# Padding of x not transferred: groups of 64 tokens by indirect gathers, blocks paired across the cores

**Profile.** How to read it: one execution, slowest core, us unless ns; L and a number is a source line. 1 busy time by engine, 2 the same in 40 slices (tenths; PEclk the granted TensorE clock), 3 DMA queues, 4 the chain that set the end, 5 groups by cost and what they waited for, 6 DMA issues and landing times.

```text
span 429.7 us, 9019 instructions; the slowest of 8 cores (426.3 to 429.7 us)
## 1 busy us (share of the span) xinstructions
PE 368.7 (86%) x3856; PEld 252.8 (59%) x3856; DVE 166.5 (39%) x418; ACT 107.4 (25%) x217; POOL 70.5 (16%) x83
## 2 busy tenths in 40 slices
PE   5999999999998999764756672887989999999993
PEld 5877777778557668611223251766866767666630
DVE  3748452225342133010302550894724434343411
ACT  2223004000253010000001212466653333333310
POOL 0003000000000000000100265213224444444000
PEclk8899999999999999967666886799899999999999
DMA  7999999999999999999999999999999999999991
GB/s 236 319 349 348 361 340 345 348 346 343 349 340 345 332 338 352 345 342 352 334 345 345 313 350 323 341 345 336 338 339 341 330 341 339 329 329 340 331 318 58
DMA packets 16526, 141.75 MB, mean 330 GB/s; under 512 B 3153, under 2 KB 3699, under 8 KB 4343
## 3 DMA queue, kind: packets, MB, share of 16 engines
q1 hardware_dynamic: 6718, 82.23, 55.6%
q0 software_dynamic: 9472, 57.80, 39.9%
q10 hardware_dynamic: 296, 1.14, 0.8%
HBM read 150.21 MB, written 0.26 MB: 350 GB/s over the span
## 4 chain that ended last, share of the span: by engine, by line
PE 65%; DMA 23%; DVE 6%; ACT 2%; another core or an unknown queue 1%; issue 1%; SPq 0%; DVEq 0%; POOLq 0%; ACTq 0%
PE ps L668 17%; DMA ring<-in_weights 17%; PE ps L1006 12%; PE ps L655 6%; DMA ring<-in_v_tab,swapped 6%; PE ps L1018 6%; PE ps L1101 4%; PE ps L909 4%; PE ps L887 3%; PE ps L1027 2%; PE ps L812 1%; PE ps L802 1%; DVE first L1515 1%; PE ps L692 1%
## 5 line engine op out<-in xcount | busy, mean ns | idle before, releaser
L668 PE MATMUL ps<-xg,ring 128*128 128x256 f32 x320 | 74.1, 392 | 3.7 <-DMA ring<-in_weights 3.7
L668 PEld LDWEIGHTS ps<-xg,ring 128*128 128x128 f32 x320 | 61.8, 196 | 15.8 <-DMA ring<-in_weights 4.1
L1006 PEld LDWEIGHTS ps<-consts,ring 128*128 128x128 f32 x480 | 56.3, 149 | 24.1 <-issue 16.3
L1006 PE MATMUL ps<-consts,ring 128*128 128x128 f32 x480 | 65.5, 291 | 4.8 <-ACT conv L596 2.8
L655 PE MATMUL ps<-ring,uq 128*32 128x256 f32 x256 | 22.9, 520 | 13.3 <-DMA ring<-in_weights 12.5
L596 ACT ACTIVATE vx<-ps 128x512 f32<-128x512 f32 x44 | 24.8, 600 | 29.8 <-PE ps L1006 27.0
L451 POOL DMA_INDIRECT ring<-in_u_tab,wanted x26 | 25.7, 989 | 39.4 <-PE ps L1006 18.7
L1101 PE MATMUL ps<-ring,vx 128*32 128x512 f32 x224 | 29.3, 603 | 2.4 <-DMA ring<-in_v_tab,swapped 2.4
L430 POOL IOTA rs_row<- 128x128 f32 x1 | 0.2, 233 | 169.0 <-DVE uq L1452 169.0
L596 ACT ACTIVATE conv<-ps 128x512 f32<-128x512 f32 x42 | 23.7, 600 | 16.7 <-PE ps L1006 16.4
L1577 DVE COPY conv<-ps 128x512 f32<-128x512 f32 x22 | 15.2, 692 | 31.2 <-PE ps L1006 30.0
(11 more groups left out here) (334 smaller groups left out, 443.2 us busy)
## 6 DMA issues: line engine op xcount, KB each, us to landing
ring<-in_weights SPq DMA_DIRECT2D x37, 2048.0 KB, 32.7
ring<-in_x_t SPq DMA_DIRECT2D x4, 512.0 KB, 9.4
ring<-in_weights SPq DMA_DIRECT2D x2, 1024.0 KB, 11.5
conv<-in_subkeys ACTq DMA_DIRECT2D x1, 1024.0 KB, 14.5
ring<-in_u_tab,wanted POOLq DMA_INDIRECT x26
ring<-in_v_tab,swapped POOLq DMA_INDIRECT x21
hops<-uq POOLq DMA_DIRECT2D x8, 32.0 KB, 9.9
out<-vx SPq DMA_DIRECT2D x2, 128.0 KB, 1.8
```

The lines of the kernel that those rows point to most:

```text
L668: last = pe.matmul(ps[:, m % 2, 0:W], slab(n)[:, c * P:(c + 1) * P], xg[:, c, :], start=(c == 0), stop=(c == NC - 1))
L1006: last = pe.transpose(ps[:, turn_bank(4 * at + q), i * P:(i + 1) * P], row(m)[:, c * P:(c + 1) * P], ident)
```

**Starting point.**

| what | value |
|---|---|
| median of 3 runs | 432.63 us (431.54 to 435.49) |
| profiled execution, its own time | 431.51 us |
| its span, slowest core (core 1) | 429.7 us |
| TensorE busy | 368.7 us (86% of the span) |
| VectorE busy | 166.5 us (39%) |
| moved by core 1's DMA engines | 141.75 MB, mean 330 GB/s |
| a pair of slabs (2 MB), issue to landing, median of 37 | 32.7 us |
| a quarter of x (512 KB), issue to landing, median of 4 | 9.4 us |
| a half pair (1 MB), issue to landing, median of 2 | 11.5 us |

**Reference program.**

```python
hn = rms_norm(x, attn_norm)
q, k, v, z, xbc, dt_raw = split(hn @ w_in)
att = rms_norm(moba_attention(q, k, v, rel_bias))        # causal over the 256 tokens
xbc = silu(causal_dwconv(xbc, conv_w, conv_b))
y = rms_norm(ssd(xs, dt, a, b_ssm, c_ssm, d_skip) * silu(z))
x = x + concat([att, y]) @ w_out
x = x + peer_ffn(rms_norm(x), wq, subkeys, u_tab, v_tab) # 128 expert rows per token
out = rms_norm(x, final_norm)
```

**Patch.** The window of x is laid out by age, as four groups of 64 tokens (512 KB each), the newest last. The newest group is one plain transfer and the first large one of the queue. The other three are zeroed in SBUF by VectorE and GpSimd and then gathered by GpSimd with three indirect DMAs, whose list of 128 row numbers per group comes in a small input; a group that is all padding has numbers out of bounds, so nothing is transferred for it. Blocks 0 and 1 leave out three groups, 2 and 3 two, 4 and 5 one, 6 and 7 none. The pairs of slabs after the first two slabs are issued only when the first slab has landed. Cores 0 to 7 compute blocks 0, 7, 1, 6, 2, 5, 3, 4. Gains and squares go by groups, the first product waits for all four, the sum of squares is one reduction per group into one row and one product with ones, and `keep_busy` makes 28 products in place of 13.

```diff
@@ -25,6 +25,7 @@
 U32 = mybir.dt.uint32
 
 CORES = 8
+BLOCK_OF_CORE = (0, 7, 1, 6, 2, 5, 3, 4)
 P = 128
 D = 2048
 W = 256
@@ -68,6 +69,10 @@
 XBC_TILES = 12
 G1, GMIX, CONVW, CONVB, DTB, ALOG, DSK, VALID = 0, 16, 32, 80, 92, 108, 124, 140
 SMALLS = 142
+AGE, AGES = 64, W // 64
+SKIPPABLE = AGES - 1
+AWAY = SKIPPABLE * P
+AGE_ORDER = [SKIPPABLE, *range(SKIPPABLE)]
 
 IDENT, FLIP, CUM, EYE, FUTURE, PAIR, IOTA = 0, 128, 256, 640, 672, 704, 768
 CONSTS = 784
@@ -132,7 +137,7 @@
             row_slots.append(slot)
             row_before.append(before)
             held.append((slot, m))
-        xt = ring[:, RING - 2:RING, :].rearrange("p a (c s) -> p (a c) s", s=W)
+        xt = ring[:, RING - 2:RING, :].rearrange("p a (b c s) -> p (a b) c s", c=NC, s=AGE)
 
 
         xg = sb("xg", [P, NC, W])
@@ -270,7 +276,9 @@
         ps = ctx.enter_context(nc.psum_tensor("ps", [P, 8, 512], F32))
 
 
-        x_landed = [sem(f"x_landed{n}") for n in range(4)]
+        x_landed = [sem(f"x_landed{n}") for n in range(AGES)]
+        ages_landed = sem("ages_landed")
+        age_cleared = [sem(f"age_cleared{n}") for n in range(SKIPPABLE)]
         smalls_landed = sem("smalls_landed")
         offsets_ready, consts_ready = sem("offsets_ready"), sem("consts_ready")
         wdt_landed = sem("wdt_landed")
@@ -379,24 +387,25 @@
 
         @block.sync
         def _(sp):
+            sp.dma_start(ages[:, :], x_rows).then_inc(ages_landed, 16)
+            newest = xt[:, AGES - 1, :, :].rearrange("p c s -> p (c s)")
+            sp.dma_start(newest, x_t[AGES - 1]).then_inc(x_landed[AGES - 1], 16)
             for n in range(2):
-
-                for k in ((0,), (1, 2, 3))[n]:
-                    quarter = xt[:, 4 * k:4 * k + 4, :].rearrange("p c s -> p (c s)")
-                    sp.dma_start(quarter, in_partitions(x_t[k])).then_inc(x_landed[k], 16)
                 alone = weights[0, n * (P // 2):(n + 1) * (P // 2), :].rearrange("p (b d) -> (p b) d", b=2)
                 sp.dma_start(slab(n), in_partitions(alone)).then_inc((first_landed, pair_landed[0])[n], 16)
             sp.dma_start(wdt[:, :, :], w_dt).then_inc(wdt_landed, 16)
             sp.dma_start(relb[0:BUCKETS, :], rel_bias).then_inc(rel_landed, 16)
             sp.dma_start(sel[:, :], selectors).then_inc(rel_landed, 16)
             for n in range(1, PAIRS):
+                if n == 1:
+                    sp.wait_ge(first_landed, 16)
                 if n == 3:
                     sp.dma_start(kmask, key_mask).then_inc(mask_landed, 16)
                 if n == HELD - 1:
 
                     sp.wait_ge(x_own_ready, 1)
-                    sp.wait_ge(xg_ready, 4)
-                    sp.wait_ge(sq_ready, 4)
+                    sp.wait_ge(xg_ready, AGES)
+                    sp.wait_ge(sq_ready, AGES)
                 if n >= HELD:
                     sp.wait_ge(slab_used, 2 * (n - HELD) + 2)
                 at = 2 * (n % HELD)
@@ -417,6 +426,16 @@
                       allow_small_or_imprecise_dtypes=True).then_inc(offsets_ready, 1)
             pool.iota(const(IOTA, TOP), [[1, TOP]], base=0, channel_multiplier=0, allow_small_or_imprecise_dtypes=True) \
                 .then_inc(offsets_ready, 1)
+
+            pool.memset(xt[:, SKIPPABLE - 1, :, :], 0.0).then_inc(age_cleared[SKIPPABLE - 1], 1)
+            pool.wait_ge(ages_landed, 16)
+            for n in range(SKIPPABLE):
+                pool.wait_ge(age_cleared[n], 1)
+                pool.indirect_dma_start(
+                    out=xt[:, n, :, :].rearrange("p c s -> p (c s)"), out_offset=None,
+                    in_=x_t.rearrange("a p d -> (a p) d"),
+                    in_offset=bass.IndirectOffsetOnAxis(ap=ages[:, n:n + 1], axis=0), bounds_check=AWAY - 1,
+                    oob_is_err=False).then_inc(x_landed[n], 16)
 
             pool.wait_ge(row_staged, 1)
             for h in range(HEADS):
@@ -485,9 +504,9 @@
                 loads[0] += 1
 
             load_table(ACT.Sqrt)
-            for n in range(4):
+            for n in AGE_ORDER:
                 act.wait_ge(x_landed[n], 16)
-                act.activation(sq[:, 4 * n:4 * n + 4, :], xt[:, 4 * n:4 * n + 4, :], ACT.Square).then_inc(sq_ready, 1)
+                act.activation(sq[:, :, n * AGE:(n + 1) * AGE], xt[:, n, :, :], ACT.Square).then_inc(sq_ready, 1)
             root(var_row[:, :], rs_row[:, :])
             act.wait_ge(dt_parts, 1)
             act.activation(dt_sum, ps[:, 5, W:2 * W], ACT.Copy).then_inc(dt_copied, 1)
@@ -663,8 +682,8 @@
                 if m >= 2:
                     pe.wait_ge(u_ready, m - 1)
                 for c in range(NC):
-                    if m == 0 and c % 4 == 0:
-                        pe.wait_ge(xg_ready, c // 4 + 1)
+                    if m == 0 and c == 0:
+                        pe.wait_ge(xg_ready, AGES)
                     last = pe.matmul(ps[:, m % 2, 0:W], slab(n)[:, c * P:(c + 1) * P], xg[:, c, :],
                                      start=(c == 0), stop=(c == NC - 1))
                 last.then_inc(slab_used, 1)
@@ -708,9 +727,7 @@
                 if m == 1:
 
                     pe.wait_ge(sq_summed, 1)
-                    for c in range(2):
-                        last = pe.matmul(ps[:, 2, 0:W], ones[:, :], sq[:, c, :], start=(c == 0), stop=(c == 1))
-                    last.then_inc(ssq_ready, 1)
+                    pe.matmul(ps[:, 2, 0:W], ones[:, :], tmp_row[:, :], start=True, stop=True).then_inc(ssq_ready, 1)
 
                     pe.wait_ge(rel_landed, 32)
                     pe.wait_ge(rel_ready, 1)
@@ -726,7 +743,7 @@
                     pe.wait_ge(consts_ready, 1)
                     for i in range(4):
                         for j in range(J):
-                            last = pe.matmul(ps[j * TO:(j + 1) * TO, 3, i * P:(i + 1) * P], xt[:, 4 * j + i, OWN:W], ident,
+                            last = pe.matmul(ps[j * TO:(j + 1) * TO, 3, i * P:(i + 1) * P], xt[:, AGES - 1, 4 * j + i, AGE - TO:AGE], ident,
                                              start=True, stop=True)
                     last.then_inc(x_own_ready, 1)
 
@@ -786,7 +803,7 @@
 
 
             pe.wait_ge(ones_ready, 1)
-            keep_busy(13)
+            keep_busy(28)
             for what, k in FIRST:
                 {"xb": xb, "q": queries, "z": output_gates, "c": c_half}[what](k)
                 if what == "xb":
@@ -1204,6 +1221,8 @@
             dve.memset(eps[:, :], EPS)
             dve.memset(ones[:, :], 1.0).then_inc(ones_ready, 1)
             dve.memset(ps[:, 5, W:2 * W], 0.0).then_inc(dt_cleared, 1)
+            for n in range(SKIPPABLE - 1):
+                dve.memset(xt[:, n, :, :], 0.0).then_inc(age_cleared[n], 1)
             dve.memset(relb[BUCKETS:BUCKETS + 1, :], -BIG).then_inc(rel_ready, 1)
 
             def make_consts():
@@ -1233,17 +1252,20 @@
             make_consts()
 
             dve.wait_ge(smalls_landed, 16)
-            for n in range(4):
+            for n in AGE_ORDER:
                 dve.wait_ge(x_landed[n], 16)
-                dve.tensor_tensor(xg[:, 4 * n:4 * n + 4, :], xt[:, 4 * n:4 * n + 4, :],
-                                  smalls[:, G1 + 4 * n:G1 + 4 * n + 4].unsqueeze(2).broadcast_to([P, 4, W]),
+                dve.tensor_tensor(xg[:, :, n * AGE:(n + 1) * AGE], xt[:, n, :, :],
+                                  smalls[:, G1:G1 + NC].unsqueeze(2).broadcast_to([P, NC, AGE]),
                                   ALU.mult).then_inc(xg_ready, 1)
 
-            for c in range(2, NC, 2):
-                dve.wait_ge(sq_ready, c // 4 + 1)
-                ins = dve.tensor_tensor(sq[:, 0:2, :], sq[:, 0:2, :], sq[:, c:c + 2, :], ALU.add)
-                if c < NC - 2:
-                    link(ins)
+            for at, n in enumerate(AGE_ORDER):
+                dve.wait_ge(sq_ready, at + 1)
+                if at == SKIPPABLE:
+                    settle()
+                ins = dve.tensor_reduce(tmp_row[:, n * AGE:(n + 1) * AGE],
+                                        sq[:, :, n * AGE:(n + 1) * AGE].rearrange("p c s -> p s c"), AX_X, ALU.add)
+                if at < SKIPPABLE:
+                    chained(ins)
                 else:
                     ins.then_inc(sq_summed, 1)
             dve.wait_ge(ssq_ready, 1)
@@ -1770,21 +1792,25 @@
     shared = {n: np.ascontiguousarray(m) for n, m in shared.items()}
     x = np.concatenate([np.zeros((OWN, D), np.float32), a["x"][0]], axis=0)
     in_maps = []
-    for core in range(CORES):
-        window = x[core * TO:core * TO + W]
-        here = (np.arange(W) >= OWN - core * TO)
+    for block in BLOCK_OF_CORE:
+        window = x[block * TO:block * TO + W]
+        here = (np.arange(W) >= OWN - block * TO)
         in_maps.append(shared | {
-            "x_t": np.ascontiguousarray(window.T.reshape(4, 4, P // RUN, RUN, W).transpose(0, 3, 2, 1, 4).reshape(4, P, 4 * W)),
+            "x_t": np.ascontiguousarray(window.T.reshape(NC, P, AGES, AGE).transpose(2, 1, 0, 3).reshape(AGES, P, NC * AGE)),
```

(13 more changed lines are left out.)

**Outcome.** Change in run time: -0.47%.

The changed kernel takes 430.79 us (median of 22 runs, 428.74 to 461.68) against 432.41 us (median of 22 runs, 430.24 to 445.34) before. In some runs of either kernel the cores of a die were several us slower, and the ratios, the counts of slowest blocks and the means per core in this document, unlike the medians, leave those runs out. The ratio is 0.9953, 95% interval 0.9933 to 0.9973: faster by half a per cent.

What follows compares the result with a forecast made beforehand. Transfers were taken to bound the kernel from its first microseconds. 432.6 - 2.0 + 0.6 = 431.2 us, perhaps half a microsecond less through the smaller first landing, gave 430.9 us, range 428.0 to 433.6.

Steps and rivals of the forecast that it cites:

- the worth of the bytes: Padding left out on the slowest core: 1.8 us if cores keep their bandwidth, about 2.3 if shared; 2.0 us taken.
- the cost of the reorganisation: Added work at the start (small transfer ahead of x, zeroing, gathers, later first product): 0.6 us in the sum.
- The late start: First product waits for all four groups; second product expected to end one or two us later on blocks 6 and 7.
- the two long pieces in the chain of waits: TensorE later stands 27.1 and 37.5 us for weights; the 27.1 us wait swallows a few microseconds of early delay.
- The transfers set the time, so a byte less is time less: DMA engines 99% busy at 347 GB/s once running; each padding group, 0.5 MB, is worth 1.5 us.
- The limit moves from block 1 to block 7, so that the slowest core gains 1.8 us: If cores keep their bandwidth, block 1 (429.7 us) drops below block 7 (427.9 us), which saves nothing.
- Whether neighbours share bandwidth was left open, with 2 us either way: Own bandwidth gives 1.8 us; shared, each new pair saves three groups, 1.5 on average per core, about 2.3 us.
- the first case: Each core keeps its own bandwidth: the limit moves from block 1 to block 7, a gain of 1.8 us.
- The first two products end one or two us later on blocks 6 and 7: At the start, the first product waits for all four groups; it began at 9.7 us, and two products took 16.7.
- A later wait of 27.1 us absorbs the late start: A few microseconds of TensorE delay at the start should vanish in its later 27.1 us wait for weights.
- The rate of the first 20 us hardly changes, the rest costs 0.6 us: The early transfer rate, 277 GB/s, hardly changes; 0.6 us is added in the sum.
- The placing of the blocks: New neighbour pairs each save three groups, 1.5 on average per core: about 2.3 us if neighbours share bandwidth.

**Why the prediction came out as it did.**

The time was forecast at 430.9 us and measured at 430.8, a ratio of 0.9953 (0.9933 to 0.9973). That the two agree so closely is partly luck: the worth of the bytes and the cost of the reorganisation were both sized too small and made each other good. The late start was sized far too small, and the two long pieces in the chain of waits were misread as idle time. The direction and the leading mechanism held.

The main cause: a core's time follows the bytes of its own transfers, and the slowest core is among those with the most. Before, that was block 1 with 141.75 MB, the slowest in 17 of 22 runs on one chip. It leaves out 1.57 MB. Block 2 falls from 141.26 to 140.21 MB, and blocks 7 and 6 stay at 140.39 and 140.14, so the largest load falls by 1.36 MB and not by 1.57. That would be 4.0 us at 340 GB/s. The reorganisation takes back 1.2 to 1.4 us: with everything of the change but all padding gathered, the kernel is slower than before, by 0.32% (0.10 to 0.54) on one chip and 0.28% (0.08 to 0.48) on another. Between that and the changed kernel's 0.9953, and 0.9964 on a further chip, lie 0.64 to 0.79%, or 2.8 to 3.4 us, for the padding left out. No chip ran both the changed kernel and the one with all rows gathered, so this difference is less sure than its parts.

**The transfers set the time, so a byte less is time less.** Right. With only blocks 0 and 1 leaving out rows, their cores ended 5.2 and 5.8 us sooner than with all rows gathered on the same chip, for 1.57 MB, which at 340 GB/s are 4.6 us. The cause of the rest isn't shown; the first product of core 0 also began 7.9 us sooner.

**The limit moves from block 1 to block 7, so that the slowest core gains 1.8 us.** Right that it moves, too low in size: 1.8 us was the gain before any cost, and the padding left out was worth some 3 us. After the costs the mean of the slowest spans fell from 437.0 to 435.1 us on a chip where both kernels were run. And it isn't block 7 alone. In 20 runs of the changed kernel block 2 was the slowest in eight, block 7 in seven, block 6 in four; on another chip block 2 in nine of ten. The forecast had looked at the groups left out and at the spans, not at the bytes of each core, in which block 2 has 140.21 MB after leaving out two groups.

**Whether neighbours share bandwidth was left open, with 2 us either way.** The runs come out close to the first case: with only cores 0 and 2 saving, they ended 5.2 and 5.8 us sooner, and cores 1 and 3 beside them 1.4 and 0.7 us (standard error 0.4), where even sharing would have given each of the four about 2.3. What one core leaves out mainly shortens its own list. Core 1's small part can have come at the end, where it went at 375 GB/s instead of 321 for 5 us once core 0 had nearly run out, or over the middle of the kernel, where its rate was 341 GB/s with its neighbour saving and 339 without; these are worth 0.8 and 0.9 us. The Trainium skill, HBM Reference, Specifications (TRN2), says that the two cores of an HBM domain share its bandwidth, at about 358 GB/s each, and that a core streaming alone measures about 425. The trace agrees in kind: 339 to 341 GB/s over 153 us with both streaming, and 375 in 5 us in which the neighbour was running out; the changed kernel has such a window too, 390 GB/s on core 1 with core 0 at 110.

**The first two products end one or two us later on blocks 6 and 7.** This step failed in size. The first two products ended 14.8 us later on the core of block 7 (41.17 for 26.41 us). Three gathers of 0.5 MB each, issued by GpSimd at 4.0 to 6.7 us, took 11.8 to 17.4 us to land, as the newest group and 2 MB of slabs were queued already, and the product now waits for all of them. The Trainium skill, DMA: Bandwidth & Descriptors, Queues, rings and completion order, says that each DMA engine goes round the queue rows for which it has work, packet by packet; by this a gather queued beside slabs moves along with them and not ahead of them. The landings are in keeping with it: no gather had landed before 15.7 us.

**A later wait of 27.1 us absorbs the late start.** Right in effect for nearly all of it on this core, wrong in what it read. The forecast took two pieces of the chain of waits, of 27.1 and 37.5 us, for TensorE standing still; they are the times of two pairs of slabs from issue to landing. In the 27.1 us TensorE was busy for 16.1, and all its waits for weights came to 17.9 us, none longer than 3.6. In the changed kernel they came to 11.6 us, and the last weights were there at 253.6 instead of 252.8 us. The 14.0 us that TensorE made up between its first two products and there were 7.2 us of idle time and 6.8 us of busy time, at a granted clock of 0.94 in place of 0.92. The lead of the queue, from issue to landing of a pair, shrank from 32.7 to 18.3 us in the median, and to 12.1 at its shortest.

That this is free isn't shown. With TensorE merely held back in the kernel before, so that its first two products ended 4.2 us later, the time was 1.0025 of before (0.9999 to 1.0051), and block 1, which set it, ended 1.5 us later with a standard error of 0.3 us.

**The rate of the first 20 us hardly changes, the rest costs 0.6 us.** Mis-sized: the reorganisation cost 1.2 to 1.4 us. On the slowest core the rate fell from 277 to 258 GB/s, 0.38 MB over 20 us, or 1.1 us at 347 GB/s. But this isn't where most of the cost lies. Two traces from one chip, with the blocks on the same cores and the same bytes, differ in the reorganisation alone: the kernel before and the one with all rows gathered. As a mean of eight cores their rates were 266 and 261 GB/s in the first 20 us, 344.5 and 342.9 in the next 80 and 341.5 and 339.5 in the 153 after that: 0.11, 0.13 and 0.31 MB, together 1.6 us at 340 GB/s. So a rate slightly lower for 250 us fits the cost, in one execution of each kernel. Its reason stays open; the late start and the shorter lead are the candidates, as holding TensorE back by 4.2 us cost as much on the slowest core. The wait of the later slabs for the first isn't it: without that wait the kernel stood at 0.9950 of before, and with it at 0.9964, on one chip, and the intervals overlap.

**The placing of the blocks.** The forecast gave it no gain if each core keeps its bandwidth. The kernel before with the blocks placed as after took 1.0004 (0.9983 to 1.0025) of its time. In the changed kernel, blocks in order gave 0.9983 (0.9946 to 1.0020), which can't be told from 0.9953 nor from no gain.

**What to carry to other kernels.**

Where every core streams to its end, list the bytes of each core before you cut any. The difference between the largest load before and the largest load after, here 1.36 MB or 4 us, is the better estimate of what the cut is worth: 2.8 to 3.4 us were measured, and 1.2 to 1.4 us went to the reorganisation that made the cut possible. A saving on a core that isn't the last helps its neighbour little, here by 0.7 to 1.4 us of 5.2 to 5.8.

A DMA piece in the chain of waits is a transfer's time from issue to landing. Before you count on it as slack, read the idle time of the engine itself. A late start of an engine that isn't the limit is mostly made up as long as its queue of transfers stays filled, but 4.2 us of it still showed as 1.5 us on the core with the most bytes.

**What was not expected of the hardware.**

A gather that moves nothing still costs packets and time. On core 0, whose three lists of rows are all out of bounds, the chain of waits after, start, us, what:

```profile
2.73 0.84 issue
3.56 10.07 DMA ring<-in_x_t,ages
...
13.66 3.51 DVE xg L1257 x3
...
17.30 2.90 PE ps L687 x6
```

The empty gather is reported landed 10.07 us after its issue, and the first product waits for it until 17.30 us. The rows left out still stand as small packets: with all rows gathered this core has 3508 packets under 512 B and without them 3892, 384 or three times 128 more, at 16670 packets in all either way. Block 2 with two groups left out has 256 more, block 5 with one has 128 more.

The cores of one die reach the search of the second routing stage some 10 us later than those of the other, and which die it is differs between chips. In the kernel before and the changed one, as profiled for this comparison, cores 0 to 3 are later than cores 4 to 7. In the kernel before, core 1 and core 7, chain of waits, start, us, what:

```profile
279.28 4.67 DVE first L1515 x3
```

```profile
268.35 4.67 DVE first L1515 x3
```

It was 278.0 to 281.2 us on the first four and 268.4 to 271.6 on the others. It isn't the blocks: with blocks 7 and 6 on cores 1 and 3 the search began at 279.8 and 279.5 us there. Nor is it the core numbers: on the chip that ran all rows gathered beside only two blocks leaving rows out, the order was reversed in all three kernels profiled there, 265.0 to 273.3 us on cores 0 to 3 and 280.5 to 282.7 on cores 4 to 7. Why isn't known.
